# Chunk steps of a state-space mixer: skip term, sum of squares, C factors and the B copy

### What is the reference?

```python
def ssd_chunked(x, dt, a, bm, cm, h0, chunk):
    ...
    acs = jnp.cumsum(dtc * a, axis=2)
    seg = acs[:, :, :, None] - acs[:, :, None, :]
    decay = jnp.exp(jnp.where(causal, seg, -jnp.inf))
    scores = jnp.einsum('bclgn,bcsgn->bclsg', cc, bc)
    wgt = scores[..., None] * decay * dtc[:, :, None]
    y_diag = jnp.einsum('bclsgk,bcsgkp->bclgkp', wgt, xc)
    decay_end = jnp.exp(acs[:, :, -1:] - acs) * dtc
    states = jnp.einsum('bclgn,bclgk,bclgkp->bcgkpn', bc, decay_end, xc)
    ...  # h_prev: the running state before each chunk
    y_off = jnp.einsum('bclgn,bcgkpn,bclgk->bclgkp', cc, h_prev, jnp.exp(acs))
    return y_diag + y_off, h_last

y = y + xs * d_skip
y = rmsnorm(y * jax.nn.silu(z), ssm_norm)          # over 768 channels
out = jnp.concatenate([pool_out, y], axis=-1) @ w_out
```

### What does the change do?

The skip factors become, for each of the six blocks, two 64-row diagonals instead of one of 128 rows, so that a block's skip product is two products of 64 rows and 64 columns. GpSimd adds the six squared tiles of a chunk into the first one with three additions (384, 128 and 128 elements per partition), and `chunk_sums` becomes one product instead of six. The C factors are loaded whole (768 KB instead of 384 KB), and ScalarE no longer copies their first half. The copy of B out of PSUM moves from VectorE to ScalarE. On VectorE, the low parts of the second token third are made ahead of the Newton iteration instead of after the first third's additions, and those of the last third after three more blocks' additions are placed in a row.

```diff
@@ -211,7 +211,7 @@
         sm_s = hh("sm_s", [NS, 2 * P])
         ytok = hh("ytok", [NS, HEADS * HD])
 
-        dsk03 = sb("dsk03", "HH", 0, [P, 4, P])
+        dsk = sb("dsk", "HH", 0, [P, YT, HD])
         xdt = [sb("xdt0", "HH", 7168, [P, HEADS, HD]), sb("xdt1", "HH", 4096, [P, HEADS, HD])]
         btok = [sb("btok0", "HH", 22528, [P, 2, P]), sb("btok1", "HH", 2048, [P, 2, P])]
         sm = [sb("sm0", "HH", 23552, [P, 2, P]), sb("sm1", "HH", 3072, [P, 2, P])]
@@ -246,7 +246,6 @@
         be_s = hl("be_s", [NS, NS])
         expa = hl("expa", [P, 1, HEADS])
         acsT = hl("acsT", [CH * HEADS, P])
-        dsk45 = hl("dsk45", [P, 2, P])
         ser = [sb(f"ser{i}", "HH", 10240 + 448 * i, [P, NTT, HEADS]) for i in range(7)]
         dtab = sb("dtab", "HH", 10240 + 3584, [NS, HEADS, HD])
         h0 = sb("h0", "HL", 8448, [P, NB, YT, ST])
@@ -330,7 +329,7 @@
             sem("wg_ready"), sem("xd_ready"), sem("yd_ready"), sem("yo_ready"), sem("st_ready"), sem("yc_done"),
             sem("hc_ready"), sem("h_upd"), sem("yt_ready"), sem("y_ev"), sem("g_done"))
         s_hout = sem("s_hout")
-        acs_c, ea_done, c_ready, xe_ready, h0_sc, c_sum = (sem("acs_c"), sem("ea_done"), sem("c_ready"), sem("xe_ready"),
+        acs_c, c_ready, xe_ready, h0_sc, c_sum = (sem("acs_c"), sem("c_ready"), sem("xe_ready"),
                                                            sem("h0_sc"), sem("c_sum"))
         s_h0 = [sem(f"s_h0{i}") for i in range(4)]
         s_ho, s_hoc, s_h0t, s_h0a, s_h0d, s_h0x, s_h0st, s_h0n, s_h0o = (
@@ -370,10 +369,6 @@
 
             ch, M = (8, NS) if q == 0 else (q - 1, P)
             return ch, M, slice(ch * P, ch * P + M)
-
-        def dsk(j):
-
-            return dsk03[:, j, :] if j < 4 else dsk45[:, j - 4, :]
 
         def y_pair(q):
 
@@ -599,8 +594,8 @@
 
             def cea_load(q_):
 
-                eng.dma_start(cea[q_ % 2][:, HG:HEADS, :].rearrange("p h l -> p (h l)"),
-                              eacs_row.rearrange("r l -> (r l)")[P * (HEADS * (q_ - 1) + HG):P * HEADS * q_].partition_broadcast(P))\
+                eng.dma_start(cea[q_ % 2][:, :, :].rearrange("p h l -> p (h l)"),
+                              eacs_row.rearrange("r l -> (r l)")[P * HEADS * (q_ - 1):P * HEADS * q_].partition_broadcast(P))\
                    .then_inc(s_x[3], 16)
 
             def h0_load(b):
@@ -794,6 +789,14 @@
                 eng.tensor_tensor(xde[q_ % 2][:, :, :], xdt[q_ % 2][:, :, :],
                                   bc(dedt[:, q_ - 1, :].unsqueeze(2), [P, HEADS, HD]), ALU.mult).then_inc(xe_ready, 1)
 
+            def add_squares(q_):
+
+                a = z[:, :, chunk(q_)[2]]
+                eng.wait_ge(r_sq, 11 + q_ + 1)
+                link(eng.tensor_tensor(a[:, 0:3, :], a[:, 0:3, :], a[:, 3:6, :], ALU.add))
+                link(eng.tensor_tensor(a[:, 0, :], a[:, 0, :], a[:, 1, :], ALU.add))
+                eng.tensor_tensor(a[:, 0, :], a[:, 0, :], a[:, 2, :], ALU.add).then_inc(g_done, 1)
+
             end_weight(1)
             end_weight(2)
             for q_ in range(2, CH + 1):
@@ -803,6 +806,9 @@
                                   bc(cd[:, q_ - 1, :].unsqueeze(2), [P, HEADS, HD]), ALU.mult).then_inc(hc_ready, 1)
                 if q_ < CH:
                     end_weight(q_ + 1)
+                add_squares(q_ - 2)
+            add_squares(CH - 1)
+            add_squares(CH)
             eng.wait_ge(q_ready, 24)
             for i in range(2):
                 link(eng.memset(qm[i][:, :, :], 0.0))
@@ -1120,18 +1126,20 @@
 
                 d_ = dec[(q_ - 1) % 3]
                 eng.wait_ge(s_x[(q_ - 1) % 3], 32 + 16 * ((q_ - 1) // 3 + 1))
-                if q_ > 1:
-                    if q_ == 2:
-                        eng.wait_ge(s_h0st, 2 * YT)
-                    eng.wait_ge(yd_ready, q_ - 1)
-                    eng.activation(cea[q_ % 2][:, 0:HG, :], d_[:, 0:HG, :], ACT.Exp).then_inc(ea_done, 1)
-                    eng.wait_ge(ea_done, q_ - 1)
                 for g in range(2):
                     for h in range(HG * g, HG * g + HG):
                         ins = eng.activation(d_[:, h, :], d_[:, h, :], ACT.Relu, bias=acs[:, q_ - 1, h:h + 1], scale=-1.0)
                     link(ins)
                     eng.activation(d_[:, HG * g:HG * g + HG, :], d_[:, HG * g:HG * g + HG, :], ACT.Exp, scale=-1.0).then_inc(e_done, 1)
 
+            def take_b(q_):
+
+                eng.wait_ge(xd_ready, 2 + q_)
+                wait(eng, st_ready, q_ - 2)
+                if q_ == 2:
+                    eng.wait_ge(s_h0st, 2 * YT)
+                eng.activation(btok[q_ % 2][:, :, :].rearrange("p g n -> p (g n)"), bank[1][:, 256:512], ACT.Copy).then_inc(t1_ev, 1)
+
             def y_square(q_):
 
                 M, tok = chunk(q_)[1:]
@@ -1143,14 +1151,18 @@
             eng.wait_ge(s_h0x, 2)
             eng.wait_ge(xd_ready, 2)
             for j in range(YT):
-                ins = eng.activation(dsk(j), ident[:, :], ACT.Copy, scale=dskip[:, j:j + 1])
+                for e in range(2):
+                    half = slice(64 * e, 64 * e + 64)
+                    ins = eng.activation(dsk[half, j, :], ident[half, half], ACT.Copy, scale=dskip[half, j:j + 1])
             link(ins)
+            take_b(1)
             eng.wait_ge(acs_c, 2)
             decays(1)
             hi_pair(U_OUT + 2)
             for q_ in range(1, CH + 1):
                 if q_ < CH:
                     decays(q_ + 1)
+                    take_b(q_ + 1)
                 y_square(q_ - 1)
 
             def pool_hi(n):
@@ -1754,7 +1766,6 @@
                 eng.wait_ge(t1, 2 * q_ + 2)
                 link(eng.tensor_tensor(xdt[o][:, 8:12, :], bank[1][:, 0:256].rearrange("p (h d) -> p h d", d=HD), by_dt(8, 12),
                                        ALU.mult))
-                link(eng.tensor_copy(btok[o][:, :, :].rearrange("p g n -> p (g n)"), bank[1][:, 256:512]))
                 eng.sem_inc(xd_ready, 1)
 
             def mask_scores(q_):
@@ -1773,10 +1784,8 @@
 
             def scale_c(q_):
 
-                eng.wait_ge(ea_done, q_ - 1)
+                eng.wait_ge(s_x[3], 32 + 16 * (q_ - 1))
                 for g in range(2):
-                    if g:
-                        eng.wait_ge(s_x[3], 32 + 16 * (q_ - 1))
                     c3 = cea[q_ % 2][:, g * HG:(g + 1) * HG, :]
                     eng.tensor_tensor(c3, c3, bc(bcT[:, 2 + g, (q_ - 1) * P:q_ * P].unsqueeze(1), [P, HG, P]), ALU.mult)\
                        .then_inc(c_ready, 1)
@@ -1910,6 +1919,9 @@
             pool_low(0)
             for k in range(YT):
                 norm_lo(2, 0, k, xs, GSSM, off=2)
+            pool_low(1)
+            for k in range(YT):
+                norm_lo(2, 1, k, xs, GSSM, off=2)
             eng.wait_ge(c_sum, CH + 1)
             link(eng.tensor_scalar(nrm[:, 0, 0:8], bank[2][:, 480:488], 1.0 / D_SSM, EPS, ALU.mult, ALU.add))
             link(eng.tensor_scalar(nrm[0:NS, 0, 8:9], bank[2][0:NS, 488:489], 1.0 / D_SSM, EPS, ALU.mult, ALU.add))
@@ -1952,14 +1964,12 @@
             add_pool(2, 2, 0)
             y_factors(2)
             add_main(2, 2, 0)
-            for n in (1, 2):
-                pool_low(n)
-                for k in range(YT):
-                    norm_lo(2, n, k, xs, GSSM, off=2)
-                if n == 1:
-                    add_pair(3, 3, 0)
-                    for m in range(2):
-                        add_pair(4 + m, m, 1)
+            add_pair(3, 3, 0)
+            for m in range(2):
+                add_pair(4 + m, m, 1)
+            pool_low(2)
+            for k in range(YT):
+                norm_lo(2, 2, k, xs, GSSM, off=2)
             for m in range(2, 4):
                 add_pair(4 + m, m, 1)
             w_pair(U_OUT + 4)
@@ -2540,6 +2550,7 @@
                     eng.wait_ge(s_h0d, NB)
                 if q_ > 1:
                     eng.wait_ge(xd_ready, 2 + q_ - 1)
+                    eng.wait_ge(t1_ev, 2 + q_ - 1)
                 for j in range(8):
                     src = xs[:, j, tok] if j < 6 else bcT[:, j - 6, tok]
                     mm = eng.transpose(bank[j // 4][0:M, P * (j % 4):P * (j % 4) + P], src, ident[:, :])
@@ -2643,7 +2654,9 @@
                 for j in range(YT):
                     o = a[:, P * j:P * j + P] if j < 4 else b[:, P * (j - 4):P * (j - 4) + P]
                     heads = [(2 * j + e, o[64 * e:64 * e + 64, :]) for e in range(2)]
-                    eng.matmul(o, dsk(j), xs[:, j, tok], start=True, stop=False)
+                    for e in range(2):
+                        half = slice(64 * e, 64 * e + 64)
+                        eng.matmul(o[half, :], dsk[half, j, :], xs[half, j, tok], start=True, stop=False)
                     if j % 3 == 0:
                         eng.wait_ge(wg_ready, 2 * q_ + j // 3 + 1)
                     for h, oh in heads:
@@ -2659,6 +2672,7 @@
 
                 tail_ = bank[y_pair(q_ + 1)[1]][:, 256:512]
                 eng.wait_ge(xe_ready, q_)
```

(7 more changed lines are left out.)

### What does the profiler show before the change?

The page is one execution under the profiler, slowest core; times in us unless marked ns, Lnnn a source line. Parts: engine busy times, 40 slices in busy tenths (PEclk is TensorE's granted clock), DMA queues, the critical chain, the costliest instruction groups (busy, mean ns, idle before and its releaser), DMA issues.

```text
span 2414.1 us, 36944 instructions
## 1 busy us (share of the span) xinstructions
PE 2348.7 (97%) x14959; PEld 2271.5 (94%) x14959; DVE 1244.8 (52%) x2305; ACT 595.4 (25%) x1012; POOL 51.4 (2%) x92
## 2 busy tenths in 40 slices
PE   7999999999999899999999998999999999999998
PEld 7999999999999899976799987899999999999998
DVE  6544444444445865455867634357444444444445
ACT  6111111111114231235523123132111111111112
POOL 0000000000000000011300000000000000000000
PEclk9999999999999999998999999999999999999999
DMA  4111111111112211066422422511111111111111
GB/s 144 39 50 36 51 52 35 52 52 49 38 45 83 74 54 37 29 193 184 134 73 101 152 88 88 177 36 53 36 52 52 52 35 52 35 52 44 43 35 72
DMA packets 185402, 166.45 MB, mean 69 GB/s; under 512 B 6643, under 2 KB 165121, under 8 KB 185049
## 3 DMA queue, kind: packets, MB, share of 16 engines
q1 hardware_dynamic: 185313, 165.19, 22.2%
HBM read 145.23 MB, written 20.04 MB: 68 GB/s over the span
## 4 chain that ended last, share of the span: by engine, by line
PE 89%; DVE 8%; issue 1%; ACT 1%; DMA 0%; SPq 0%; DVEq 0%; ACTq 0%
PE bank L2198 27%; PE bank L2199 27%; PE bank L2200 27%; PE bank L2740 1%; DVE h_lo L1309 1%; DVE w_lo L1289 1%; PE bank L2625 1%; PE bank L2646 1%; PE bank L2752 1%; PE bank L2650 1%; PE bank L2761 0%; PE bank L2848 0%; DVE amax L2056 0%; DVE rb L1274 0%; DVE ntmp L1273 0%
## 5 line engine op out<-in xcount | busy, mean ns | idle before, releaser
L2198 PE MATMUL bank<-h_hi,w_hi 128*128 128x352 f32 x3120 | 1014.7, 325 | 5.6 <-DVE h_lo L1893 2.9
L2199 PE MATMUL bank<-h_lo,w_hi 128*128 128x352 f32 x3120 | 1003.1, 322 | 0.0
L2200 PE MATMUL bank<-h_hi,w_lo 128*128 128x352 f32 x3120 | 1003.0, 321 | 0.0
L2198 PEld LDWEIGHTS bank<-h_hi,w_hi 128*128 128x128 f32 x3120 | 588.2, 189 | 8.2 <-issue 4.6
L2199 PEld LDWEIGHTS bank<-h_lo,w_hi 128*128 128x128 f32 x3120 | 589.5, 189 | 0.8
L2200 PEld LDWEIGHTS bank<-h_hi,w_lo 128*128 128x128 f32 x3120 | 587.8, 188 | 0.0
L1374 DVE SCALAR_TENSOR_TENSOR x<-bank,x 128x352 f32<-128x352 f32 x528 | 276.1, 524 | 190.9 <-PE bank L2200 190.5
L2198 PE MATMUL bank<-mid_hi,w_hi 128*128 128x352 f32 x1056 | 342.3, 324 | 8.1 <-DVE x L1374 8.1
L2199 PE MATMUL bank<-mid_lo,w_hi 128*128 128x352 f32 x1056 | 339.2, 321 | 0.0
L2200 PE MATMUL bank<-mid_hi,w_lo 128*128 128x352 f32 x1056 | 338.7, 321 | 0.0
L1289 DVE TENSOR_TENSOR w_lo<-w_raw,w_hi 128x1024 fp32r<-128x1024 f32 x190 | 228.4, 1231 | 52.7 <-ACT w_hi L841 50.9
(11 more groups left out here) (326 smaller groups left out, 1516.0 us busy)
## 6 DMA issues: line engine op xcount, KB each, us to landing
w_raw<-in_w_gate_dram SPq DMA_DIRECT2D x44, 512.0 KB, 3.9
w_raw<-in_w_up_dram SPq DMA_DIRECT2D x44, 512.0 KB, 4.7
w_raw<-in_w_down_dram SPq DMA_DIRECT2D x44, 512.0 KB, 4.0
w_raw<-in_w_in_dram SPq DMA_DIRECT2D x18, 512.0 KB, 4.8
x_spill<-x SPq DMA_DIRECT2D x6, 1408.0 KB, 6.2
kring<-in_cache_mem_k_dram SPq DMA_DIRECT2D x8, 1024.0 KB, 5.0
vring<-in_cache_mem_v_dram SPq DMA_DIRECT2D x8, 1024.0 KB, 5.0
dec<-acs_row SPq DMA_DIRECT2D x8, 768.0 KB, 6.0
```

The lines of the kernel that those rows point to most:

```text
L2198: eng.matmul(out, a_hi, b_hi, start=first, stop=False)
L2199: eng.matmul(out, a_hi, b_lo, start=False, stop=False)
L2200: return eng.matmul(out, a_lo, b_hi, start=False, stop=last)
```

### What were the times without the change?

| | |
|---|---|
| median of 3 runs | 2423.1 us |
| the profiled execution's own time | 2416.2 us |
| its span in the profile | 2414.1 us |
| TensorE busy | 2348.7 us (97%) |
| VectorE busy | 1244.8 us (52%) |
| ScalarE busy | 595.4 us (25%) |
| GpSimd busy | 51.4 us (2%) |
| mean granted clock of TensorE | 0.986 |
| chunk steps in the trace, first to last instruction of `chunk_y` line 2650 | 1135.0 to 1211.2 us |

### What was predicted before the run?

It took TensorE to bound the chunk steps, with VectorE close behind as second limit. Its terms, 6.5 + 0.5 - 0.5 + 4.3 = 10.8 us of gain, led to a forecast of 2412.5 us, between 2406 and 2420 us.

### Did it help?

The edit hardly moved the run time (-0.27%).

| | kernel before | changed kernel |
|---|---|---|
| median, first comparison (8 runs each) | 2421.96 us | 2415.04 us |
| ratio, 95% interval | | 0.9973 [0.9964, 0.9982] |
| median, second comparison (23 and 12 runs) | 2420.46 us | 2415.41 us |
| ratio, 95% interval | | 0.9986 [0.9974, 0.9997] |
| profiled execution's own time, first and second trace | 2416.2, 2422.56 us | 2415.41, 2418.88 us |

The change is faster by 0.14% to 0.27%, 3 to 7 us. The executions of one kernel spread by more than that (31 runs of the kernel before on one chip: 2412.59 to 2424.09 us), so two single traces can't be subtracted from each other; the whole is judged by medians, and stages are compared over two traces of each kernel.

A forecast was written before the change was run, and what follows sets the result against it.

The forecast's parts named there:

- TensorE paces the chunk steps before, at 10.0 us each: Chunk steps, kernel before: the chain of waits runs almost wholly on TensorE, about 10.0 us a step.
- One sum product instead of six takes 6.2 us off six steps: Chunk steps: the sum of squares falls from 1.23 us to 0.2 us a step, 6.2 us over six full steps.
- VectorE's own step is 8.9 us, so both engines fit, with no room: Chunk steps: without the copy of B VectorE needs 8.9 us, TensorE 9.0 us; VectorE becomes the second limit.
- VectorE ends some steps late, 0.5 us in all: Chunk steps: 0.5 us taken off the gain for steps that VectorE ends late.
- The skip products as 64-row pairs change nothing: Skip products in the chunks: two overlapping 64-row products take what one takes now, 0.42 us; no gain counted.
- The strongest way to the other side: Skip products: 64-row pairs run one after the other, 20 us over 48 blocks, 2433 us; chance of slower 0.04.
- The first steps give 0.5 us: First chunk steps, which VectorE ends: taking two copies of B off it gives 0.5 us.
- Behind the chunks the wait of 2.7 us goes, TensorE waits 2 us at the first spread instead, and 4.3 us remain: Behind the chunks: 2.7 us low-parts wait goes; 1.6 us of shorter sums remain after a 2 us wait; 4.3 us gain.

### Why was the prediction right in sign and range, and where a step failed?

The prediction said 2412.5 us in 2406 to 2420 us, a gain of 10.8 us; measured were 2415.04 us and a gain of 6.9 us in the first comparison (8 runs each), and 2415.41 us with a gain of 3 to 5 us when both kernels ran once more on one chip (12 and 23 runs). The main cause of the measured outcome: the chunk steps, which were to give more than half of the gain, gave none. TensorE lost its sums and waited for VectorE instead; a step takes 10.26 us at the full clock where it took 10.0 us, since GpSimd's additions and VectorE's products hold each other up. From the first skip product to the transposes of the last state two traces of the kernel before took 80.1 and 84.3 us, two of the changed one 84.0 and 83.8 us. The gain that remains comes from behind the chunks: from those transposes to the first score product of the attention the kernel before took 200.0 and 200.4 us, the changed one 193.9 and 194.1 us.

- *TensorE paces the chunk steps before, at 10.0 us each.* Right, in both traces: VectorE waited for it.
- *One sum product instead of six takes 6.2 us off six steps.* This is the term that failed. TensorE's own part came out as said, from 1.40 us busy to 0.28 us, but none of it reached the end.
- *VectorE's own step is 8.9 us, so both engines fit, with no room.* Right without the additions, and this is the step of the reasoning that failed. With the three additions left out, and nothing else, the step was 8.92 us. With them it was 10.27 us. The prediction gave the additions on GpSimd no price on VectorE. The operation that weighs the scores, with both operands in SBUF, takes 0.95 us alone and 1.7 us beside a GpSimd operation; with the additions both such operations of a step are hit, and the two that scale C go from 0.95 us to 1.21 us each: 0.80 + 0.53 = 1.33 us a step. The trace of the kernel before had it to be seen: the pair of weighing operations took 2.58 us where two free ones take 1.81 us, because GpSimd was weighing x under the first of them. The additions lengthen too: 1.00 and 0.45 us where VectorE is idle, 1.71 and 1.05 us beside it. VectorE's operations that read PSUM kept their times (gate 0.69 us, x 0.69 us). The Trainium skill, "SBUF — State Buffer", section "SBUF: two separate sides", says that VectorE, in an operation with two SBUF inputs, and GpSimd, in one that reads SBUF, take one port pair in turn, each for its whole instruction. The trace agrees with that: 0.95 us became 1.70 us when GpSimd had 0.9 us left of its operation at VectorE's start, and 1.21 us when it had 0.4 us left.
- *VectorE ends some steps late, 0.5 us in all.* Far too small: VectorE ended every one of the full steps. TensorE waited 1.2 to 1.4 us for the state in each, and 2.9 us before the last chunk, which then ran some 3 us at half clock and took 10.0 us instead of 9.0 us.
- *The skip products as 64-row pairs change nothing.* Near: a block went from 1.00 to 0.95 us, about 2.4 us of TensorE time over 48 blocks, none of it on a path that VectorE ends. The strongest way to the other side, pairs run one after the other for 20 us, didn't come: four instructions of 64 rows and the change of shape took 0.37 us in each block, where the two of 128 rows took 0.42 us.
- *The C factors loaded whole.* The prediction priced no wait for them, and there was none on the path: ScalarE waited 11.2 us in all for the decay rows that queue behind them, while VectorE never waited for ScalarE.
- *The first steps give 0.5 us.* Two copies of B did leave VectorE there, but the half-clock stretch of these steps moves by more: 20.0 and 23.6 us in two traces of the kernel before, 21.6 and 21.4 us in two of the changed one. No run separates the term.
- *Behind the chunks the wait of 2.7 us goes, TensorE waits 2 us at the first spread instead, and 4.3 us remain.* The mechanism was right: the wait went, the new one was 1.8 us. From the transposed state to the first spread the time fell from 13.1 to 12.2 us, 0.9 us where 1.6 us was said, as GpSimd's last additions slowed VectorE's low parts (3.83 instead of 3.06 us for six); with the additions left out it was 11.7 us. These two make 3.6 us in the trace. The stage gave 6.1 and 6.3 us in the two pairs of traces, and most of the rest, some 2.6 us, is a stretch that the prediction had no term for: in both traces of the kernel before, TensorE ran 5.7 and 6.0 us at half clock behind the wait (0.49 us an instruction instead of 0.32 us), and in both of the changed one at the full clock.
- *What the clock gave.* When both kernels ran once more, the mean granted clock was 0.9863 for the changed one against 0.9842, about 4.4 us at 2.1 us per 0.001, an estimate from two executions of the kernel before. That fits a gain that is clock time in good part, but does not show it, as a mean over the whole kernel doesn't say where the time went. The first chunk steps don't carry it: they ran at 0.91 and 0.71 before and at 0.84 twice after. Open is also why VectorE's new order alone, whose trace lost both the wait and the half-clock stretch and took 5 us less behind the chunks, took only 0.04% less time over ten runs (from 0.17% less to 0.09% more).

That the time lies in the range is in part luck. Without the 6.2 us of the sums the prediction's own terms leave 4.6 us, and slower chunk steps and slower low parts took from these. That 3 to 7 us were measured all the same owes something to half-clock time behind the chunks that it did not foresee. It gave a gain of over 0.2% a chance of 0.85; the first comparison had 0.27%, the second 0.14%. Its terms also add up to 2412.3 us, not 2412.5 us.

Had the additions not slowed VectorE, the four full steps would have been 8.92 us each instead of 10.27 us; with the additions left out, the chunks took 77.4 us from the first skip product to the transposes of the last state, 6.6 us less than with them. As a whole that kernel measured 0.9965 of the one before, against 0.9973 and 0.9986 with the additions: 2 to 5 us better, part of the rest going into a wait of 2.3 us for the norm's factors. With the six products back on TensorE and no additions, a step took 9.87 us, so handing the sums to GpSimd cost time in the chunks.

### What carries over to other kernels?

Before work moves to GpSimd, list VectorE's operations that read two SBUF operands at that time; two engines that are each well under 100% busy can still stretch each other's operations, here VectorE's from 0.95 to 1.7 us. Look for it in the minimum and maximum of an operation's duration before the change, not in its mean. When TensorE's share of a step shrinks, work out the second engine's step with the new company that its operations get, and not from the old rows alone.

### What did the runs show of the hardware that was not expected?

- Two 64-row products, on both halves of the rows and columns and into one PSUM bank, took 0.37 us with the change of shape, four instructions; the 128-row product took 0.42 us, two instructions.
- Two operations that overlap both pay: VectorE's 0.95 us became 1.75 us, and GpSimd's 1.00 us became 1.71 us in the same stretch, where a slowdown of one side alone could have been hidden.
- Executions of one unchanged kernel, on one chip, spread over 2412.59 us at a granted clock of 0.987 to 2424.09 us at 0.982. A single trace of a stage with half-clock stretches can be 4 us off: from the first skip product to the transposes of the last state the kernel before took 80.1 us in one trace and 84.3 us in the other.
